# Half of the expert weights summed in DRAM and multiplied in by GpSimd, with the top-k in four rounds

## The chip, the cores and the metric

One core of one Trainium2 chip runs the kernel. The metric is the device time of one execution in microseconds (us), as the median of several runs. The engines are TensorE (PE; its weight loads are listed as PEld), VectorE (DVE), ScalarE (ACT), GpSimd (POOL) and SyncE (SP, which issues most transfers).

## The reference

A trunk of two layers on 256 tokens of width 1024, all float32. Each layer has a mixing part (an input projection of 50 blocks of 128 columns, a gated linear recurrence, differential attention, sliding-window attention, gates and an output projection) and then the expert part, which the change is about:

```python
q = (h @ w_q).reshape(T, 8, 2, 128)                      # 8 heads, two halves
scores = einsum('thcd,hckd->thck', q, sub_keys)          # 128 keys for each half
s1, i1 = top_k(scores[:, :, 0], 16);  s2, i2 = top_k(scores[:, :, 1], 16)
cand_s, cand_i = s1 + s2 (all pairs), 128 * i1 + i2      # 256 candidates a head
top_s, pos = top_k(cand_s, 16);  idx = cand_i[pos];  g = softmax(top_s)
out[t] = sum over heads and 16 picks of g * gelu(h[t] . u[idx]) * v[idx]   # 16384 experts
```

The kernel doesn't gather experts. It computes gelu(h . u) for all 16384 experts and all tokens, multiplies each by the weight that the token gives to the expert (zero for nearly all), and multiplies the result with all of v.

## The kernel before

All weights come as one stream of 1 MB pairs of blocks (128 rows x 1024 columns each), loaded by SyncE into `raw`, which has two slots (`load_pairs`, line 220). ScalarE copies each half block rounded into `w_hi` (line 251), VectorE subtracts to get `w_lo` (line 264), and TensorE multiplies three times for each product (lines 282 to 284, or 297 to 299), so that float32 precision is kept. The ring of `w_hi` and `w_lo` holds two blocks. Every engine has one program in order, written out by hand; semaphores order the engines, and each engine has `split_hi` or `split_lo` of the next block before its own work for this one.

The expert part (`peer_*`) of a layer goes in these stages:

- 16 query blocks, and the scores of both halves for 16 units (one unit is one head of one half of the tokens, with 128 tokens on the partitions).
- The U stage: 128 blocks of u. TensorE multiplies block after block, 24 matmuls of 256 columns each. ScalarE applies gelu and writes the slices of `A` (128 partitions x 128 blocks x 256 tokens; line 1216). Between the blocks VectorE does the top-k: for each unit the best 16 of two lists of 128 keys, over two blocks each (lines 1317 to 1330); then the candidate sums, once for all units (lines 1346 and 1347, 18 instructions); then for each unit the best 16 of 50 candidates and their indices, over four blocks each (lines 1359 to 1383); then one softmax (lines 1387 to 1404). For its exponential ScalarE loads a table and then the gelu table again (lines 1254 and 324).
- The picks are transposed by TensorE after 112 blocks (line 1471), so that tokens lie along the columns.
- The one-hot stage, once U is over: 64 groups of four tokens. VectorE compares the first index with an iota (line 1421) and makes two of the four weighted one-hot rows of the second index (line 1425); ScalarE makes the other two (lines 1264 and 1273). TensorE multiplies the two (line 1480), which gives every token's 128x128 weights in PSUM, and VectorE multiplies them into `A` (line 1431, `weigh`).
- The V stage: 128 blocks of v, with `A` as the stationary operand, split like the weights (lines 388 and 392). ScalarE's first split of `A` waits for the last group.

GpSimd does masks and the powers of the norms: `norm_pool` (line 350), and in the mixing part, after the last head's sink values (line 562), the power over 16 columns for the norm of the differential heads (line 565). VectorE waits for that power in the loop over the branch blocks (line 963).

At the start of the first layer SyncE also builds a table of relative positions in DRAM (`rel_hankel`, eight transfers of 384 rows of 1 KB, line 431), between loads of the stream.

Of the kernel before, what the change touches and what calls it, by code (L numbers as in the profile page):

```python
# [23 lines left out]
F32 = mybir.dt.float32  # L24
# [17 lines left out]
N_GROUPS = SEQ // 4  # L42
# [25 lines left out]
C_ID, C_IOTA, N_CST = 0, 128, 256  # L68
# [9 lines left out]
PAIR_RANKS = sum(n > 1 for n in CAND_N)  # L78

# [57 lines left out]
def trunk(nc, stream, vecs, cst, rel_bias, bucket_onehot, lam_consts, final_g, diff_lambda, sinks,  # L137
# [6 lines left out]
    with top:  # L144
# [31 lines left out]
        halfpow = sb(top, "halfpow", [P, 16])  # L176
        bank = [top.enter_context(nc.psum_tensor(f"bank{i}", [P, 512], F32)) for i in range(8)]
# [3 lines left out]
        hankel = nc.dram_tensor("rel_hankel", (N_BIAS, P, SEQ), F32, kind="Internal").ap()  # L181

# [30 lines left out]
        lists_in, lists_top, lists_out = flag("lists_in", 0, 16), flag("lists_top", 0, 16), flag("lists_out", 0, 2)  # L213
        cand_done, cand_in, cand_top = flag("cand_done", 0, 1), flag("cand_in", 0, TT * PEER_HEADS + 1), flag("cand_top", 0, TT * PEER_HEADS)
        soft_in, soft_out, routed = flag("soft_in", 0, 1), flag("soft_out", 0, 1), flag("routed", 0, 1)
# [234 lines left out]
        with ExitStack() as part:  # L450
# [95 lines left out]
            def mix_gpsimd(pool, layer):  # L546
                for m in range(16):
# [14 lines left out]
                    pool.tensor_copy(prob(s, 1)[:, :, 2 * P:2 * P + 1], ns).then_inc(sink_in.sem, 1)  # L562

# [558 lines left out]
        with ExitStack() as part:  # L1122
# [4 lines left out]
            picks_t = sb(part, "picks_t", [P, 4, SEQ])  # L1127
# [4 lines left out]
            whole = sb(part, "whole", [P, TT, P], I32)  # L1132
# [6 lines left out]
            FREE = 112  # L1139
# [3 lines left out]
            flat = A[:, 112:128, :].rearrange("p a b -> p (a b)")  # L1143
            UNITS = TT * PEER_HEADS
# [10 lines left out]
            B_U, B_V = N_WQ, N_WQ + N_U  # L1155
            def peer_sync(sp, layer):
# [26 lines left out]
            def peer_scalar(act, ch, layer):  # L1183
# [17 lines left out]
                def lists_from_top(p, s):  # L1201

                    act.wait_ge(lists_top.sem, lists_top.base + p + 1)
                    act.activation(s16[:, bass.ds(p * 2, 2), :], best[:, s, :, :], ACT.Copy)
                    return act.activation(i16[:, bass.ds(p * 2, 2), :], best_at[:, s, :, :], ACT.Copy)

                def stage_lists(p, s):
                    act.activation(lists[:, s, :, :], score[:, bass.ds(p * 2, 2), :], ACT.Copy).then_inc(lists_in.sem, 1)
                act.wait_ge(sc_read.sem, sc_read.base + 8)
                stage_lists(0, 0)  # L1210
                stage_lists(1, 1)
# [8 lines left out]
                plain(0, 2)  # L1220
                with act.Fori(0, 7) as n:
                    for i in range(4):
                        k, ring = n * 4 + (2 + i), (B_U + 2 + i) % 4
                        split_hi(act, k + (B_U + 1), (ring + 1) % 4)
                        if i % 2 == 0:
                            s = i // 2
                            lists_from_top(n * 2 + s, s)
                            stage_lists(n * 2 + (2 + s), s)
                        read_gelu(k, ring)
                for k in range(30, 36):  # L1230
                    ring = (B_U + k) % 4
                    split_hi(act, B_U + k + 1, (ring + 1) % 4)
                    if k in (30, 32):
                        lists_from_top((k - 2) // 2, (k - 2) // 2 % 2).then_inc(lists_out.sem, 1)
                    if k == 35:
                        act.wait_ge(cand_done.sem, cand_done.base + 1)
                        act.activation(lists[:, 0, 0, 0:N_CAND], cand[:, 0, :], ACT.Copy).then_inc(cand_in.sem, 1)
                    read_gelu(k, ring)
                with act.Fori(0, UNITS - 1) as n:
                    for i in range(4):  # L1240
                        k, ring = n * 4 + (36 + i), (B_U + 36 + i) % 4
                        split_hi(act, k + (B_U + 1), (ring + 1) % 4)
                        if i == 3:
                            act.wait_ge(cand_top.sem, cand_top.base + n + 1)
                            act.activation(one(sel_s[:, bass.ds(n, 1), :]), best[:, 0, 0, :], ACT.Copy)
                            act.activation(lists[:, 0, 0, 0:N_CAND], one(cand[:, bass.ds(n + 1, 1), :]), ACT.Copy).then_inc(cand_in.sem, 1)
                        read_gelu(k, ring)
                plain(96, 4)
                split_hi(act, B_U + 101, (B_U + 101) % 4)
                act.wait_ge(cand_top.sem, cand_top.base + UNITS)  # L1250
                act.activation(sel_s[:, UNITS - 1, :], best[:, 0, 0, :], ACT.Copy).then_inc(cand_in.sem, 1)
                read_gelu(100, (B_U + 100) % 4)
                act.wait_ge(soft_in.sem, soft_in.base + 1)
                act.activation(sel_s, sel_s, ACT.Exp).then_inc(soft_out.sem, 1)
                table_of(act, ch, ACT.Gelu_apprx_tanh)
                plain(101, FREE - 101)
# [27 lines left out]
                src = lambda k: one(A[:, bass.ds(k, 1), :])  # L1284
                act.wait_ge(g_read.sem, g_read.base + N_GROUPS)
# [9 lines left out]
            def peer_vector(dve, ch, layer):  # L1295
# [9 lines left out]
                with dve.Fori(0, 8) as n:  # L1305
                    dve.sem_clear(s_top)
                    for s in range(2):
                        done = 6 * s
# [4 lines left out]
                        half = lambda j: split_half(dve, n * 4 + (B_U + 1 + 2 * s + j // 2), (1 + 2 * s + j // 2) % 4, j % 2)  # L1313
                        dve.wait_ge(lists_in.sem, lists_in.base + n * 2 + (s + 1))
# [20 lines left out]
                split_half(dve, B_U + 33, 1, 0)  # L1335
                dve.wait_ge(lists_out.sem, lists_out.base + 2)
                for i in range(PAIR_RANKS + 1):
                    m = CAND_N[i] if i < PAIR_RANKS else TOPK - PAIR_RANKS
                    o = CAND_OFF[i]
                    if i < PAIR_RANKS:  # L1340
                        s1, s2 = spread(s_pair[:, :, 0, i:i + 1], 2, m), s_pair[:, :, 1, 0:m]
                        i1, i2 = spread(i_pair[:, :, 0, i:i + 1], 2, m), i_pair[:, :, 1, 0:m]
                    else:
                        s1, s2 = s_pair[:, :, 0, i:TOPK], spread(s_pair[:, :, 1, 0:1], 2, m)
                        i1, i2 = i_pair[:, :, 0, i:TOPK], spread(i_pair[:, :, 1, 0:1], 2, m)
                    dve.tensor_tensor(cand[:, :, o:o + m], s1, s2, ALU.add)
                    ins = dve.scalar_tensor_tensor(out=cand_i[:, :, o:o + m], in0=i1, scalar=float(KEYS), in1=i2, op0=ALU.mult, op1=ALU.add)
                    if i == PAIR_RANKS:
                        ins.then_inc(cand_done.sem, 1)
                    elif i < 7:  # L1350
                        split_half(dve, B_U + 33 + (i + 1) // 2, (1 + (i + 1) // 2) % 4, (i + 1) % 2)

                val, rest, big, at = lists[:, 0, 0, 0:N_CAND], again[:, 0, 0:N_CAND], best[:, 0, 0, :], best_at[:, 0, 0, :]
                with dve.Fori(0, UNITS) as n:
                    dve.sem_clear(s_top)
                    half = lambda j: split_half(dve, n * 4 + (B_U + 37 + j // 2), (1 + j // 2) % 4, j % 2)
                    dve.wait_ge(cand_in.sem, cand_in.base + n + 1)
                    half(0)
                    dve.max(big[:, 0:8], val).then_inc(s_top, 1)
                    half(1)  # L1360
                    dve.wait_ge(s_top, 1)
                    dve.max_index(at[:, 0:8], big[:, 0:8], val)
                    dve.match_replace(rest, big[:, 0:8], val, TAKEN).then_inc(s_top, 1)
                    half(2)
                    dve.wait_ge(s_top, 2)
                    dve.max(big[:, 8:16], rest).then_inc(s_top, 1)
                    half(3)
                    dve.wait_ge(s_top, 3)
# [37 lines left out]
                for j in range(4, 24):  # L1406
                    half(j)
# [5 lines left out]
                with dve.Fori(0, 4) as n:  # L1413
                    for i in range(4):
                        split_lo(dve, n * 4 + (B_U + 113 + i), (i + 1) % 4)
# [190 lines left out]
```

## Time and profile before

| What | us |
|---|---|
| median of 3 runs (lowest, highest) | 2602.56 (2602.34, 2605.15) |
| the profiled execution | 2601.39 |
| its span in the profile | 2599.2 |
| TensorE, VectorE, ScalarE, GpSimd busy | 2428.6, 1764.0, 1557.0, 28.6 |
| share of the chain that ended last | TensorE 80%, VectorE 10%, ScalarE 4%, DMA 2% |

The chain is followed back from the last instruction: at each step to what released it, or to the instruction before it on its engine. An engine that is busy for much of the span may still be waited for by nobody. Matmuls are pipelined, so their listed lengths overlap.

### The profile page before, as it was taken

The page shows a single profiled execution, that of the slowest core. Times are in us where ns is not written, and L with a number is a line of the kernel's source. Part 1 is how long each engine was busy: PE and PEld are TensorE (multiplying, and loading weights), DVE is VectorE, ACT ScalarE, POOL GpSimd, SP SyncE. Part 2 cuts the span into 40 slices and gives each one's busy share as a digit, 9 for nine tenths or more (in the row PEclk, how much of TensorE's full clock was granted, in tenths as well). Part 3 has the DMA queues.
Part 4 walks back from the last instruction along what each step waited for, and adds up shares of the span by engine and source line. Part 5 has one row for each costly group of instructions (what it writes and reads, how often), then busy time and mean ns, then how long its engine had stood idle before and what let it go on. Part 6 is the DMA issues. An engine that isn't in the chain of part 4 may idle for free.

```text
span 2599.2 us, 53634 instructions
## 1 busy us (share of the span) xinstructions
PE 2428.6 (93%) x16770; PEld 2236.2 (86%) x16770; DVE 1764.0 (68%) x4132; ACT 1557.0 (60%) x3530; POOL 28.6 (1%) x96
## 2 busy tenths in 40 slices
PE   7898989999999679999999989999999996899998
PEld 7788889999999568888889978899999985688887
DVE  4557775687764986666656667748777659866666
ACT  4476755555554875555556676556555558655555
POOL 0000100000000000000000001000000000000000
PEclk9999999999999999999999999999999999999999
DMA  5544445455545005555544543444555430255554
GB/s 187 168 167 145 147 146 178 157 183 178 185 170 179 16 36 192 194 193 193 194 162 169 171 141 125 172 163 166 190 178 179 177 145 0 83 192 194 193 193 170
DMA packets 116278, 413.66 MB, mean 159 GB/s; under 512 B 7860, under 2 KB 18028, under 8 KB 115948
## 3 DMA queue, kind: packets, MB, share of 16 engines
q1 hardware_dynamic: 116204, 412.73, 45.8%
q8 instruction: 40, 0.66, 0.1%
q14 instruction: 34, 0.28, 0.0%
HBM read 411.09 MB, written 4.23 MB: 160 GB/s over the span
## 4 chain that ended last, share of the span: by engine, by line
PE 80%; DVE 10%; ACT 4%; issue 3%; DMA 2%; DVEq 1%; POOL 0%; ACTq 0%; SPq 0%; POOLq 0%
PE bank L282 16%; PE bank L284 15%; PE bank L283 15%; PE bank L297 9%; PE bank L298 9%; PE bank L299 9%; DVE hot L1421 3%; DMA raw<-stream 2%; DVE w_lo L264 2%; DVE hot L1425 1%; ACT w_hi L251 1%; DVE A L1431 1%; ACT L324 1%; PE bank L374 1%; PE bank L1041 1%
## 5 line engine op out<-in xcount | busy, mean ns | idle before, releaser
L264 DVE TENSOR_TENSOR w_lo<-raw,w_hi 128x512 fp32r<-128x512 f32 x1512 | 1028.0, 689 | 759.4 <-ACT w_hi L251 747.1
L251 ACT ACTIVATE w_hi<-raw 128x512 fp32r<-128x512 f32 x1512 | 905.6, 626 | 395.8 <-PE bank L299 307.6
L282 PE MATMUL bank<-h_hi,w_hi 128*128 128x256 f32 x3360 | 965.5, 287 | 26.3 <-DVE w_lo L264 24.7
L283 PE MATMUL bank<-h_lo,w_hi 128*128 128x256 f32 x3360 | 955.3, 284 | 0.0
L284 PE MATMUL bank<-h_hi,w_lo 128*128 128x256 f32 x3360 | 954.9, 284 | 0.0
L282 PEld LDWEIGHTS bank<-h_hi,w_hi 128*128 128x128 f32 x3360 | 648.8, 193 | 36.8 <-DVE w_lo L264 28.4
L283 PEld LDWEIGHTS bank<-h_lo,w_hi 128*128 128x128 f32 x3360 | 649.4, 193 | 0.5
L284 PEld LDWEIGHTS bank<-h_hi,w_lo 128*128 128x128 f32 x3360 | 649.2, 193 | 0.0
L297 PE MATMUL bank<-w_hi,a_hi 128*128 128x512 f32 x1088 | 423.7, 389 | 8.3 <-issue 5.0
L299 PE MATMUL bank<-w_hi,a_lo 128*128 128x512 f32 x1088 | 423.3, 389 | 0.0
L298 PE MATMUL bank<-w_lo,a_hi 128*128 128x512 f32 x1088 | 423.3, 389 | 0.0
L1216 ACT ACTIVATE A<-bank 128x256 f32 (+1 forms) x256 | 98.1, 383 | 340.6 <-PE bank L284 340.6
L297 PEld LDWEIGHTS bank<-w_hi,a_hi 128*128 128x128 f32 x1088 | 204.2, 188 | 51.5 <-issue 5.3
L299 PEld LDWEIGHTS bank<-w_hi,a_lo 128*128 128x128 f32 x1088 | 204.2, 188 | 42.3
L298 PEld LDWEIGHTS bank<-w_lo,a_hi 128*128 128x128 f32 x1088 | 204.2, 188 | 42.3
L1480 PE MATMUL bank<-hot 128*128 128x128 f32 x1024 | 144.6, 284 | 78.2 <-DVE hot L1425 70.0
L1480 PEld LDWEIGHTS bank<-hot 128*128 128x128 f32 x1024 | 125.7, 191 | 97.0 <-issue 76.6
L282 PE MATMUL bank<-o_hi,w_hi 128*128 128x256 f32 x384 | 111.2, 290 | 11.0 <-DVE o_lo L910 7.0
L1273 ACT ACTIVATE hot<-picks,picks_t 128x128 f32<-128x128 f32 x256 | 111.7, 483 | 4.3 <-PE bank L1480 1.6
L283 PE MATMUL bank<-o_lo,w_hi 128*128 128x256 f32 x384 | 107.9, 281 | 0.0
L284 PE MATMUL bank<-o_hi,w_lo 128*128 128x256 f32 x384 | 107.8, 281 | 0.0
L392 DVE TENSOR_TENSOR a_lo<-A,a_hi 128x256 fp32r<-128x256 f32 x256 | 107.1, 418 | 1.0 <-ACT a_hi L388 1.0
(186 smaller groups left out, 1976.6 us busy)
## 6 DMA issues: line engine op xcount, KB each, us to landing
raw<-stream SPq DMA_DIRECT2D x378, 1024.0 KB, 4.8
hank<-rel_hankel SPq DMA_DIRECT2D x16, 256.0 KB, 2.7
rel_hankel<-rel_line SPq DMA_DIRECT2D x8, 384.0 KB
hank<-rel_hankel SPq DMA_DIRECT2D x16, 128.0 KB, 2.0
A<-subkeys SPq DMA_DIRECT2D x2, 1024.0 KB, 4.9
x<-x_in SPq DMA_DIRECT2D x2, 512.0 KB, 3.9
pr<-lru_w SPq DMA_DIRECT2D x2, 512.0 KB, 7.6
out<-x SPq DMA_DIRECT2D x4, 256.0 KB, 2.0
```

The source lines that it names most:

```text
L251: act.activation(w_hi[:, (ring % 2) * 2 + k, :], raw[:, slot, sub, 512 * k:512 * k + 512], ACT.Copy).then_inc(w_hi_done, 1)
L264: dve.tensor_tensor(w_lo[:, q, :], raw[:, slot, sub, 512 * k:512 * k + 512], w_hi[:, q, :].bitcast(F32), ALU.subtract).then_inc(w_parts, 1)
L282: pe.matmul(ps, hi, rhs_hi(4 * k + c), start=first, stop=False)
L283: pe.matmul(ps, hi, rhs_lo(4 * k + c), start=False, stop=False)
L284: ins = pe.matmul(ps, lo, rhs_hi(4 * k + c), start=False, stop=last)
L297: pe.matmul(ps, hi, w_hi[:, q, :], start=first, stop=False)
L298: pe.matmul(ps, hi, w_lo[:, q, :], start=False, stop=False)
L299: return pe.matmul(ps, lo, w_hi[:, q, :], start=False, stop=last)
L392: dve.tensor_tensor(a_lo[:, a, :], src(k), a_hi[:, a, :].bitcast(F32), ALU.subtract).then_inc(a_parts.sem, 1)
L1216: act.activation(one(A[:, bass.ds(k, 1), :]), bank[ring % 2][:, 0:SEQ], ACT.Gelu_apprx_tanh).then_inc(up_read.sem, 1)
L1273: ins = act.activation(hot[:, s, 1, k, :], dist[:, s, k - 1, :], ACT.Relu, scale=picks_t[:, 3, bass.ds(t, 1)], bias=picks_t[:, 2, bass.ds( ...
L1480: ins = pe.matmul(bank[2 + s][:, P * k:P * k + P], hot[:, s, 0, k, :], hot[:, s, 1, k, :], start=True, stop=True)
```

## The change

The tokens 0 to 127 and 128 to 255 are now treated differently.

- For tokens 128 to 255 everything stays as it was, with 32 groups instead of 64.
- For tokens 0 to 127 each weight is added by an indirect DMA of GpSimd into a cleared DRAM tensor `spread_w` (128 x 128 x 128): for each head and each of its 16 ranks one transfer adds 128 values, one from each partition, at 128 computed addresses. The next head's transfers wait until all of the head before have landed. After the U stage GpSimd fetches `spread_w` in 16 tiles of 512 KB, four ahead, into the space of `h_hi` and `h_lo`, and multiplies each into its part of `A`. ScalarE's first split of `A` waits for the 16 multiplications too.
- The tensor is cleared in the mixing part of each layer by 16 DMAs of GpSimd of 512 KB each, which stand ahead of the power of line 565 in its program.
- The top-k goes in rounds of 2, 2, 4 and 8 units. The first three rounds are the eight heads of tokens 0 to 127. Each round has its lists (2 blocks a unit), its candidate sums (2 blocks), its best candidates (4 blocks a unit) and its softmax with both table loads (2 blocks). At the end of a round ScalarE also stages the first two lists of the next.
- The picks of the last round are ready later: transposes come after 118 blocks instead of 112.

```diff
-N_GROUPS = SEQ // 4
+N_GROUPS = P // 4
+ROUND_HEADS = (2, 2, 4, 8)
+BUILD_BLOCKS, SOFT_BLOCKS = 2, 2
+ROUND_AT = [6 * ROUND_UNIT[r] + (BUILD_BLOCKS + SOFT_BLOCKS) * r for r in range(N_ROUNDS)]
...
+                if layer == 0:
+                    pool.memset(zeros[:], 0.0).then_inc(zeros_set, 1)
+                    pool.wait_ge(zeros_set, 1)
+                for i in range(16):
+                    pool.dma_start(spread_w[layer][8 * i:8 * i + 8].rearrange("e (a b) t -> (e a) (b t)", a=16).rearrange("p (n f) -> p n f", f=512),
+                                   spread(zeros[:].rearrange("p (n f) -> p n f", n=1), 1, 2)).then_inc(cleared.sem, 16)
 
                 pool.wait_ge(on_sum.sem, on_sum.base + 1)
                 pool.tensor_tensor(orstd, oss, halfpow[:, 0:16], ALU.pow).then_inc(on_pow.sem, 1)
...
+            def peer_gpsimd(pool, layer):
+
+                cells = spread_w[layer].rearrange("a b (t o) -> (a b t) o", o=1)
+                pool.wait_ge(cleared.sem, cleared.base)
+                for h in range(PEER_HEADS):
+                    if h in ROUND_UNIT:
+                        pool.wait_ge(mass_done.sem, mass_done.base + ROUND_UNIT.index(h) + 1)
+                    if h:
+                        pool.wait_ge(scattered.sem, scattered.base + 16 * TOPK * h)
+                    for r in range(TOPK):
+                        pool.indirect_dma_start(cells, bass.IndirectOffsetOnAxis(ap=cell_at[:, h, r:r + 1], axis=0), mass[:, h, r:r + 1], None,
+                                                compute_op=ALU.add).then_inc(scattered.sem, 16)
+                pool.wait_ge(scattered.sem, scattered.base + 16 * P)
+                pool.wait_ge(up_read.sem, up_read.base + 2 + B_V)
+
+                def fetch(i):
+                    pool.dma_start(spread_tile[i % 4], spread_w[layer][:, 8 * i:8 * i + 8, :]).then_inc(spread_in[i % 4].sem, 16)
+                for i in range(4):
+                    fetch(i)
+                for i in range(16):
+                    pool.wait_ge(spread_in[i % 4].sem, spread_in[i % 4].base + 16 * (i // 4 + 1))
+                    part_a = A[:, 8 * i:8 * i + 8, 0:P]
+                    pool.tensor_tensor(part_a, part_a, spread_tile[i % 4], ALU.mult).then_inc(spread_done.sem, 1)
+                    if i + 4 < 16:
+                        pool.wait_ge(spread_done.sem, spread_done.base + i + 1)
+                        fetch(i + 4)
...
             def peer_scalar(act, ch, layer):
...
+                    split_hi(act, B_U + end + 1, (B_U + end + 1) % 4)
+                    act.wait_ge(cand_top.sem, cand_top.base + ROUND_UNIT[r] + heads)
+                    act.activation(sel_s[:, heads - 1, :], best[:, 0, 0, :], ACT.Copy).then_inc(cand_in.sem, 1)
+                    if r + 1 < N_ROUNDS:
+                        stage_lists(r + 1, 0)
+                        stage_lists(r + 1, 1)
+                    read_gelu(end, (B_U + end) % 4)
+                    act.wait_ge(soft_in.sem, soft_in.base + r + 1)
+                    act.activation(sel_s[:, 0:heads, :], sel_s[:, 0:heads, :], ACT.Exp).then_inc(soft_out.sem, 1)
+                    table_of(act, ch, ACT.Gelu_apprx_tanh)
...
+                act.wait_ge(spread_done.sem, spread_done.base + 16)
                 act.wait_ge(g_read.sem, g_read.base + N_GROUPS)
                 part_hi(act, src, 0, 0)
...
             def peer_vector(dve, ch, layer):
...
+                for r in range(N_ROUNDS):
+                    best_lists(r)
+                    candidates(r)
+                    best_candidates(r)
+                    tail = B_U + ROUND_AT[r] + 6 * ROUND_HEADS[r] + BUILD_BLOCKS + 1
+                    half = lambda j: split_half(dve, tail + j // 2, (tail + j // 2) % 4, j % 2)
                     half(0)
+                    soft_sum = soft_terms(r)
                     half(1)
+                    if r < N_ROUNDS - 1:
+                        mine = slice(ROUND_UNIT[r], ROUND_UNIT[r + 1])
+                        dve.tensor_scalar(cell_at[:, mine, :], sel_i[:, 0:ROUND_HEADS[r], :], float(P), consts[:, C_ROW:C_ROW + 1], ALU.mult, ALU.add)
+                        half(2)
+                        half(3)
+                        soft_weights(r, soft_sum, mass[:, mine, :]).then_inc(mass_done.sem, 1)
...
-                    a = A[:, :, bass.ds(g * 4, 4)]
+                    a = A[:, :, bass.ds(g * 4 + P, 4)]
```

`best_lists`, `candidates`, `best_candidates`, `soft_terms` and `soft_weights` hold the instructions of lines 1317 to 1404, for the units of one round; `candidates` has four `w_lo` halves between its 18 instructions where there were eight.

## Rows read from the trace of the kernel before

**Rows 1.** The page: busy us of each engine, and the chain's shares.
```profile
PE 2428.6 (93%) x16770; PEld 2236.2 (86%) x16770; DVE 1764.0 (68%) x4132; ACT 1557.0 (60%) x3530; POOL 28.6 (1%) x96
PE 80%; DVE 10%; ACT 4%; issue 3%; DMA 2%; DVEq 1%; POOL 0%; ACTq 0%; SPq 0%; POOLq 0%
```
**Rows 2.** Stretches: busy us (instructions) by engine, granted clock, DMA share, GB/s.
```profile
484.00:573.00 89.00, 89.00 (x744) 89.00 (x743) 75.50 (x302) 52.10 (x136) 0.00 (x0) 1.00 0.54 186
590.00:760.00 170.00, 170.00 (x1419) 170.00 (x1419) 127.70 (x298) 88.96 (x206) 0.00 (x0) 1.00 0.52 180
760.00:772.00 12.00, 9.44 (x72) 9.24 (x71) 8.15 (x17) 7.55 (x14) 0.00 (x0) 0.92 0.42 163
849.00:957.00 108.00, 72.67 (x504) 60.97 (x504) 107.05 (x252) 95.34 (x251) 0.00 (x0) 1.00 0.00 0
```
**Rows 3.** Chain of waits in the one-hot stage, second layer: start, us, what.
```profile
2186.04 0.69 DVE hot L1421
2189.47 0.69 DVE hot L1421
```
**Rows 4.** GpSimd's memsets and copies by line; timelines; a VectorE product by line.
```profile
L551 POOL MEMSET hank<- x16: 144/144/146, 184.1 to 1536.7; 64x64 f32 x16
L555 POOL MEMSET hank<- x16: 197/198/198, 262.8 to 1596.4; 64x128 f32 x16
L562 POOL COPY pr<-small x16: 180/186/722, 263.4 to 1597.1; 128x2 f32<-128x2 f32 x16
...
263.39 0.66 POOL L562 COPY pr<-small 128x2 f32<-128x2 f32 x1
263.31 0.69 DVE L264 TENSOR_TENSOR w_lo<-raw,w_hi 128x512 fp32r<-128x512 f32 x1 [1.54 <-ACT w_hi L251]
...
L963 DVE TENSOR_TENSOR o_own<-o_own,small x4: 1217/1217/1218, 339.7 to 1624.9; 128x1024 f32<-128x1024 f32 x4
```
**Rows 5.** DMA issues (KB, median us to landing); one line's issue in ns.
```profile
raw<-stream SPq DMA_DIRECT2D x378, 1024.0 KB, 4.8
hank<-rel_hankel SPq DMA_DIRECT2D x16, 128.0 KB, 2.0
x<-x_in SPq DMA_DIRECT2D x2, 512.0 KB, 3.9
small<-sinks SPq DMA_DIRECT2D x2, 8.0 KB, 6.0
...
L527 SPq DMA_DIRECT2D hank<-rel_hankel x16: 359/360/371, 260.1 to 1592.8; - x16
```
**Rows 6.** Timelines of GpSimd and VectorE around the power; the stretch before it.
```profile
316.26 0.19 POOL L562 COPY pr<-small 128x2 f32<-128x2 f32 x1
330.04 3.28 POOL L565 TENSOR_TENSOR small<-small,halfpow 128x16 f32<-128x16 f32 x1 [13.59 <-DVE small L950]
339.70 1.22 DVE L963 TENSOR_TENSOR o_own<-o_own,small 128x1024 f32<-128x1024 f32 x1
316.00:340.00 24.00, 21.20 (x186) 19.16 (x187) 17.55 (x52) 17.98 (x44) 3.67 (x4) 1.00 0.26 89
```
**Rows 7.** Timeline of ScalarE and chain of waits around the softmax.
```profile
764.13 0.38 ACT L1216 ACTIVATE A<-bank 128x256 f32<-128x256 f32 x1 [1.35 <-PE bank L284]
...
769.53 0.39 PE bank L282
773.07 0.21 PE bank L284
```
**Rows 8.** Candidate sums by form in the U stage; ScalarE's wait for them.
```profile
L1346 DVE TENSOR_TENSOR A<-A 128x32 f32<-128x32 f32 x3 | 0.6, 186 | 0.0
ACT hot L1237 <- DVE A L1347: 1.7, 1, 1.7
```
**Rows 9.** Waits and landings of the stream from 40 to 130 us, beside rel_hankel.
```profile
ACT w_hi L251 <- DMA raw<-stream: 22.2, 7, 3.8
DMA to landing us min/median/max: 4.8/11.6/12.3
```

More of the change, by code:

```diff
@@ L78 @@
 PAIR_RANKS = sum(n > 1 for n in CAND_N)
+ROUND_HEADS = (2, 2, 4, 8)
+N_ROUNDS = len(ROUND_HEADS)
+ROUND_UNIT = [sum(ROUND_HEADS[:r]) for r in range(N_ROUNDS)]
+BUILD_BLOCKS, SOFT_BLOCKS = 2, 2
+ROUND_AT = [6 * ROUND_UNIT[r] + (BUILD_BLOCKS + SOFT_BLOCKS) * r for r in range(N_ROUNDS)]
 def spread(ap, dim, n):
@@ L1131, in trunk @@
             best_f = sb(part, "best_f", [P, TOPK])
-            whole = sb(part, "whole", [P, TT, P], I32)
+            whole = sb(part, "whole", [P, P], I32)
             diag_peer = picks[:, 0, :, :]
@@ L1155, in trunk @@
             B_U, B_V = N_WQ, N_WQ + N_U
+            spread_tile = [one_tile.bitcast(F32).rearrange("p (k t) -> p k t", t=P)
+                           for one_tile in [part_tile[:, 4 * i:4 * i + 4, :].rearrange("p c s -> p (c s)") for part_tile in (h_hi, h_lo) for i in range(2)]]
+            def peer_gpsimd(pool, layer):
[22 more added lines that the diff above has]
+                        fetch(i + 4)
             def peer_sync(sp, layer):
@@ L1239, in peer_scalar @@
[L1239 to L1247, printed above, removed]
@@ L1302, in peer_vector, with best_lists @@
                 blocks_loop(dve, 1, N_WQ - 1, ahead)
-                with dve.Fori(0, 8) as n:
+                def best_lists(r):
                     dve.sem_clear(s_top)
-                    for s in range(2):
-                        done = 6 * s
+                    for u in range(ROUND_HEADS[r]):
+                        s, done = u % 2, 6 * u
+                        at_blk = B_U + ROUND_AT[r] + 1 + 2 * u
                         val = [lists[:, s, c, :] for c in range(2)]
@@ L1353, in peer_vector, with candidates @@
[L1353 to L1357, printed above, removed]
+                def candidates(r):
+                    heads = ROUND_HEADS[r]
+                    at = B_U + ROUND_AT[r] + 2 * heads + 1
+                    split_half(dve, at, at % 4, 0)
+                    dve.wait_ge(lists_out.sem, lists_out.base + 2 * r + 2)
+                    for i in range(PAIR_RANKS + 1):
+                        m = CAND_N[i] if i < PAIR_RANKS else TOPK - PAIR_RANKS
+                        o = CAND_OFF[i]
+                        if i < PAIR_RANKS:
+                            s1, s2 = spread(s_pair[:, 0:heads, 0, i:i + 1], 2, m), s_pair[:, 0:heads, 1, 0:m]
+                            i1, i2 = spread(i_pair[:, 0:heads, 0, i:i + 1], 2, m), i_pair[:, 0:heads, 1, 0:m]
+                        else:
+                            s1, s2 = s_pair[:, 0:heads, 0, i:TOPK], spread(s_pair[:, 0:heads, 1, 0:1], 2, m)
+                            i1, i2 = i_pair[:, 0:heads, 0, i:TOPK], spread(i_pair[:, 0:heads, 1, 0:1], 2, m)
+                        dve.tensor_tensor(cand[:, 0:heads, o:o + m], s1, s2, ALU.add)
+                        ins = dve.scalar_tensor_tensor(out=cand_i[:, 0:heads, o:o + m], in0=i1, scalar=float(KEYS), in1=i2, op0=ALU.mult, op1=ALU.add)
+                        if i == PAIR_RANKS:
+                            ins.then_inc(cand_done.sem, 1)
+                        elif i in (1, 3, 5):
+                            j = (i + 1) // 2
+                            split_half(dve, at + j // 2, (at + j // 2) % 4, j % 2)
@@ L1407, in peer_vector @@
+                for j in range(4, 16):
                     half(j)
@@ L1469, in peer_tensor @@
                 for i in range(3):
-                    for t in range(TT):
-                        ins = pe.transpose(bank[4 + i][:, P * t:P * t + P], picks[:, i, t, :], ident)
-                    ins.then_inc(rt_done.sem, 1)
+                    pe.transpose(bank[4 + i][:, 0:P], picks[:, i, 1, :], ident).then_inc(rt_done.sem, 1)
                 blocks_loop(pe, B_U + FREE, N_U - FREE, body)
@@ L1509, in _ @@
                     norm_pool(pool)
+                    peer_gpsimd(pool, layer)
                 begin(DEPTH, False)
```

218 lines of the change are left out of this document (113 added, 105 removed).

## The prediction

> **What bounds the kernel now.** I read the shares of the chain of waits first: TensorE holds 80% of the span and VectorE 10% [rows 1]. Then I cut one layer's expert part (first layer, 476 to 1306 us) into stretches [rows 2]. In the U stretch (484 to 760, the build of the candidates between the two rows shown) TensorE is busy in every microsecond while VectorE is busy 75 to 85% and ScalarE 52 to 59%; the stream of weights needs half of the DMA engines. Between 849 and 957 it is the other way round: VectorE 107.05 of 108.00 us, TensorE 72.67, no DMA at all. There VectorE builds one-hot tables and multiplies weights into A, 64 groups of four tokens, and V cannot start before the last. The chain there is VectorE: its first instruction of every second group starts 3.43 us after the one before [rows 3], so 1.71 us a group. V after it is the stream through TensorE again. The change takes half of the groups out of the stretch that VectorE bounds and gives their work to GpSimd, which stands idle: 28.6 us busy in the whole span [rows 1].
>
> **What goes.** 32 of 64 groups: 32 x 1.71 = 54.8 us a layer; as many stay. What stands in their place is GpSimd's own path, which V now waits for as well.
>
> **GpSimd's path after U.** It waits for U's end (tiles lie over h_hi and h_lo), fetches sixteen tiles of 512 KB, four ahead, and multiplies each into A (128x1024).
> - One multiplication: no row has it. A write alone: memsets of 64 and 128 columns take 144 and 198 ns [rows 4], 0.84 ns a column, so 1024 columns in one pass take 0.95 us; two reads and a write one after the other take three passes, 2.8 us. VectorE does this shape in 1.22 us [rows 4]. I take two passes, 2.0 us. [...] The Trainium skill (GPSIMD Engine Reference, Elementwise) measures 4497 ns for 2048 columns of a two-input add; by that my estimate would be 2.25 us, and the path 4 us longer.
> - One issue of a DMA on GpSimd: SyncE's issues take 0.36 us, a 128 KB tile lands 2.0 us after its issue [rows 5]. I take 1.3 us, between the two.
> - Landing of 512 KB: 3.9 us [rows 5].
> Path: 1.3 + 3.9 for the first tile, 12 x (2.0 + 1.3 + 0.2 for semaphores), 4 x 2.0, in all 55.2 us. The bytes are no limit: in U 0.54 of the DMA engines carry 186 GB/s [rows 2], 2.9 us a MB at full share, so 8.4 MB need 24 us and find the DMA empty.
> VectorE's half and GpSimd's path are thus equal, but they hinder each other. In this trace a 128x2 copy on GpSimd takes 0.19 us, and 0.66 us where it starts inside VectorE's w_lo subtraction, which has two SBUF inputs; it ends when that ends [rows 4]. Of a group's 1.71 us the one-hot compare (0.68, two SBUF inputs) is such a piece [rows 3]. I add 7 us, between 0 and 16 x 2.0 = 32. Stage: 55.2 + 0.5 + 7 = 63 instead of 108, **gain 45 us a layer**.
>
> **What it costs in U.**
> - Softmax runs four times instead of once, each with two table loads. The chain shows what one costs: ScalarE reads a block at 764.13, loads two tables, and TensorE restarts at 769.53; it then runs at 0.21 us a matmul instead of 0.12 until 773.7, the lower of its two levels (1.2 of 2.4 GHz), and the granted clock of the stretch is 0.92 [rows 2, 7]. 72 matmuls instead of 100 in 760 to 772 are 3.4 us, the eight slow ones after it 0.7: 4.1 us. The two copies that stage the next round have the form of that read (128x256, 0.38 us) and fall into the 1.35 us that ScalarE waited before it [rows 7]. Three more: **12.3 us**. Bounds: 3 x 2.6 (idle alone) and 3 x 5.4 (no work ahead).
> - Building candidates: four times 18 instructions in two blocks instead of once in four. Small ones take 0.186 us [rows 8], 18 of them 3.4 us, and four w_lo halves 2.8 us: 6.2 us in two blocks of 24 x 0.12 = 2.88 us, so 0.4 late, with a block of w_lo ready ahead. I take 1 us for each extra: **3 us**, from 0 to 7 (the 1.7 us that ScalarE waited here [rows 8], four times).
> - Clearing: 16 DMA issues on GpSimd stand ahead of its power for the norm of the differential heads. GpSimd is free at 316.45, the power starts at 330.04 and ends at 333.32, VectorE uses it at 339.70 [rows 6]: 13.6 + 6.4 = 20 us of cover. At 1.3 us, 16 issues and the memset take 21.5: **2 us**; at 0.36 nothing, at 2.0 us 13 us, and VectorE's w_lo is queued behind that wait. The 8.4 MB (24 us of the engines) meet a DMA share of 0.26 in the 24 us from 316 [rows 6], and most of them fit there.
> - Scatter: 128 indirect DMAs of 128 four-byte elements, beside the stream. The nearest row is the building of rel_hankel: beside 8 DMAs of 384 rows the stream made ScalarE wait 22.2 us [rows 9], 0.93 us for 128 rows. That bound is 119 us a layer; zero is the other, as a pair of blocks lasts 5.76 us and its load lands in 4.8 [rows 5]. Those rows lay ahead of the stream in its own queue; these are in another and 256 times smaller in bytes (4 against 1024 a row), so I stay near zero: **5 us**.
> - Will the scatter be over when U ends? Heads 0-1 are ready after block 16 (476 + 16 x 2.88 + 4 = 526), U ends at 847 + 15 = 862: 336 us, less 8 waits between heads of 2.0, for 128 issues. So 2.5 us each are covered. The rows bound one by 0.36 (an issue) and 6.0 us (128 rows of 64 bytes from issue to landing) [rows 5]; I take 2.0, as the 128-row tile lands, and cost it at nothing.
> - The 2048 fewer columns of transposes and picks are under 1 us.
>
> **Sum.** 45 - 12.3 - 3 - 2 - 5 = 22.7 us a layer, 45.4 for two. The profiled execution took 2601.39 (2599.2 span and 2.2 around it), 1.2 under the median of 2602.56; from the median, **2557 us**. Its own range, by the bounds of multiplication, issues and hindrance: 2520 to 2590.
>
> **Rivals.**
> - *The scatter is late* (slower side). Beyond 2.5 us an indirect DMA, each microsecond costs 128 us a layer, all of it ahead of the fetches, with every engine idle; from 2.68 us the gain is gone. At 3.0 us it is 64 us late: 2602.6 + 2 x (64 - 22.7) = 2685 us. For it: the landings of small pieces in this trace, 2.0 to 6.0 us, and a GpSimd that also waits for VectorE's two-input work, which fills half of U. Against it: only between heads is a landing waited for.
> - *The elements disturb the stream.* At a third of the rel_hankel bound, 40 us a layer instead of 5: 2627 us. For it: loads beside those rows landed after 11 to 12 us [rows 9]. Against it: the DMA engines are half free in U.
> - *GpSimd and VectorE take turns.* Each multiplication holds the one-hot compare back for its whole length: 54.8 + 32 = 87 us, gain 21 instead of 45: 2605 us, no gain. For it: the stretched copy [rows 4]. Against it: in 2.0 us VectorE has 1.03 us of one-input work a group to do, and GpSimd's issues leave it room. The Trainium skill (SBUF — State Buffer, Who interferes with whom) calls it an exclusive lock, which a VectorE instruction with two SBUF inputs and a GpSimd instruction that reads SBUF hold for their whole length; by that rule this rival, or half of it, would come. The trace agrees as far as the copy that took 0.66 instead of 0.19 us; no run here shows VectorE waiting for GpSimd.
>
> **Chances.** The forecast 59%, late scatter 24%, disturbed stream 9%, turns 8%. What this kernel's measurement can tell from no change is about 0.2%, 5 us. Faster 0.60, within 0.05, slower 0.35: of the late scatter and the disturbed stream nearly all is slower, the turns fall on both sides. Range: from 2515 (stage at VectorE's 55 us, stream undisturbed) up to 2660, which takes in the disturbed stream, the turns and a scatter of up to 2.9 us; what is left out is about 0.03 below and 0.16 above.
>
> **What would show it.** In the stretches of the changed kernel: from the last U matmul to the first V matmul 60 to 66 us instead of 110, VectorE about 55 busy in it, GpSimd's 16 multiplications at 2.0 us; four ScalarE table pairs a layer with 4 us of TensorE each; indirect DMAs spaced by 2 us, the last landing before U's end; raw loads near 4.8 us. It is wrong if the last indirect DMA lands after U's end, if the raw loads in U take above 8 us, or if w_lo in the mixing part waits for GpSimd's power by more than 5 us.

## The result: 2594.11 us, 0.33% faster where 1.7% was forecast

| | before | after |
|---|---|---|
| median of six runs (lowest, highest), us | 2602.45 (2601.1, 2605.15) | 2594.11 (2591.75, 2597.2) |
| the profiled execution, us | 2601.39 | 2597.2 |
| its span, us | 2599.2 | 2595.4 |

The ratio is 0.9967, with a 95% interval of 0.9955 to 0.9980: a small gain, but clear of the noise. The forecast was 2557. The profiled execution of the changed kernel is the slowest of its six, so its trace shows a gain of 4 us where the medians show 8.

The page of the changed kernel: busy time of each engine, the chain's shares, and three transfers (count, KB, median us to landing). Against [rows 1], GpSimd has gone from 28.6 to 576.8 us, and TensorE still holds 80% of the chain, VectorE 9% instead of 10%.

```profile
PE 2388.9 (92%) x16252; PEld 2200.5 (85%) x16252; DVE 1741.7 (67%) x4020; ACT 1475.5 (57%) x3298; POOL 576.8 (22%) x449
...
spread_w<-zeros POOLq DMA_DIRECT2D x32, 512.0 KB, 14.7
h_hi<-spread_w POOLq DMA_DIRECT2D x16, 512.0 KB, 3.8
h_lo<-spread_w POOLq DMA_DIRECT2D x16, 512.0 KB, 3.8
```

Cut into stages by the chain of waits (the last `x` addition of a mixing part and of V, the last matmul of U, the last `weigh`; the query blocks between the mixing part and U, 65.8 us, and 67.3 in the first layer after, are left out), the two traces compare so:

| us | layer 1 before | after | layer 2 before | after |
|---|---|---|---|---|
| mixing part up to its last `x` addition | 410.0 | 413.6 | 386.4 | 390.7 |
| U stretch | 371.0 | 380.3 | 371.0 | 380.4 |
| from U's end to the last `weigh` | 112.1 | 96.1 | 112.1 | 96.0 |
| V | 348.1 | 348.1 | 347.4 | 347.5 |

So the stage after U, which was to shrink by 45 us, shrank by 16, and U and the mixing part took most of that back. Stretches of the first layer after the change (bounds, length, then busy us by engine in the order of the page, granted clock, DMA share, GB/s):

```profile
816.00:861.00 45.00, 45.00 (x370) 44.91 (x369) 20.24 (x34) 21.45 (x45) 2.05 (x2) 0.98 0.54 177
861.00:914.00 53.00, 15.50 (x66) 13.16 (x64) 51.50 (x33) 16.82 (x45) 46.24 (x32) 0.54 0.53 167
914.00:957.00 43.00, 29.59 (x192) 25.22 (x192) 41.44 (x96) 32.28 (x84) 0.48 (x1) 0.93 0.00 0
957.00:1305.00 348.00, 346.73 (x1530) 287.20 (x1531) 220.17 (x385) 201.13 (x384) 0.00 (x0) 1.00 0.55 190
```

The third and the second line are to be read together. In 43 us without GpSimd VectorE does 96 instructions; in 53 us beside GpSimd it does 33, and is listed busy in 51.50 of them. It isn't idle, and yet it gets little done: its instructions are long. (TensorE has 66 matmuls in that stretch, and its granted clock there is 0.54, so it is at the lower of its two levels, 1.2 of 2.4 GHz, for most of it; the chain of waits stands on VectorE.) The two engines side by side, in timelines of the changed kernel (start, us, line, operation, count); first GpSimd:

```profile
862.13 1.22 POOL L1197 DMA_DIRECT2D h_hi<-spread_w  x2 [43.77 <-ACT A L1270]
...
876.04 2.36 POOL L1203 TENSOR_TENSOR A<-A,h_lo 128x1024 f32<-128x1024 f32 x1
878.69 0.57 POOL L1197 DMA_DIRECT2D h_lo<-spread_w  x1 [0.30 <-POOL A L1203]
879.28 2.35 POOL L1203 TENSOR_TENSOR A<-A,h_hi 128x1024 f32<-128x1024 f32 x1
881.93 0.58 POOL L1197 DMA_DIRECT2D h_hi<-spread_w  x1 [0.30 <-POOL A L1203]
882.53 2.37 POOL L1203 TENSOR_TENSOR A<-A,h_hi 128x1024 f32<-128x1024 f32 x1
```

and VectorE, with the chain of waits at the last four products under it:

```profile
865.45 0.68 DVE L1514 TENSOR_TENSOR hot<-consts,picks_t 128x512 f32<-128x512 f32 x1
...
876.01 2.95 DVE L1514 TENSOR_TENSOR hot<-consts,picks_t 128x512 f32<-128x512 f32 x1
878.88 3.10 DVE L1518 TENSOR_SCALAR hot<-consts,picks_t 128x128 f32<-128x128 f32 x2
881.91 0.67 DVE L1524 TENSOR_TENSOR A<-A,bank 128x512 f32 x1
882.50 2.95 DVE L1514 TENSOR_TENSOR hot<-consts,picks_t 128x512 f32<-128x512 f32 x1
...
904.86 9.99 DVE hot L1518 x2
...
952.33 0.68 DVE hot L1514
```

The compare that takes 0.68 us before the first product and after the last (0.69 in [rows 3]) takes 2.95 beside one: it starts just ahead of the product of 876.04 and ends 0.56 us after it. The pair of one-hot rows, one SBUF input each and 0.60 us for both without GpSimd, takes 3.10 and ends 0.35 us after its product. It is the first row that is held; it starts 0.40 us ahead of the product, while GpSimd still issues a fetch, and alone it would have been over before the product began. What holds it in that time isn't shown; an issue by itself doesn't, as the pairs beside the first four issues, from 862.13 on, take 0.60 to 0.62 us. The second row and `weigh`, whose second input is in PSUM, fall into the issue between two products and keep their 0.33 and 0.67 us. (No `weigh` of this run lies beside a product; in `e2_lazy_quarters` below, one lies at 868.39 inside two products and takes 0.69.) While GpSimd works at its cycle of 3.25 us a tile (2.36 product, 0.58 issue, 0.31 between), VectorE gets a group done in 6.5 us instead of 1.71. Where no fetch is left to issue, the last four products follow each other and one pair waits 9.99 us through all of them. After that the groups go at 1.71 us.

### The profile page after: what moved, and what is told of

It is laid out like the page before. It is cut to its first block, busy times and chain, and to the rows that moved or that the text cites. A ratio compares the mean times of both kernels' runs of the same rounds, so it can differ in the third digit from the quotient of the medians.

```text
span 2595.4 us, 50606 instructions
## 1 busy us (share of the span) xinstructions
PE 2388.9 (92%) x16252; PEld 2200.5 (85%) x16252; DVE 1741.7 (67%) x4020; ACT 1475.5 (57%) x3298; POOL 576.8 (22%) x449
## 4 chain that ended last, share of the span: by engine, by line
PE 80%; DVE 9%; ACT 5%; DMA 3%; issue 3%; DVEq 1%; POOL 0%; SPq 0%; ACTq 0%; POOLq 0%
PE bank L295 16%; PE bank L296 15%; PE bank L297 15%; PE bank L310 9%; PE bank L312 9%; PE bank L311 9%; DVE hot L1518 3%; DMA raw<-stream 3%; DVE w_lo L277 2%; DVE hot L1514 2%; ACT w_hi L264 2%; ACT L337 1%; PE bank L387 1%; DVE A L1524 1%; PE bank L1061 1%
## 5 line engine op out<-in xcount | busy, mean ns | idle before, releaser
L1191 POOL DMA_INDIRECT spread_w<-mass,cell_at x256 | 430.1, 1680 | 370.0 <-issue 205.7
L1270 ACT ACTIVATE A<-bank 128x256 f32<-128x256 f32 (+1 forms) x256 | 98.2, 383 | 334.6 <-PE bank L297 334.6
L363 POOL TENSOR_TENSOR rstd<-ms,halfpow 128x1 f32<-128x1 f32 x10 | 5.5, 552 | 964.2 <-DVE ms L356 964.2
L1571 PE MATMUL bank<-hot 128*128 128x128 f32 x512 | 89.3, 329 | 101.4 <-DVE hot L1518 95.9
L1571 PEld LDWEIGHTS bank<-hot 128*128 128x128 f32 x512 | 76.1, 228 | 114.7 <-issue 102.8
```

The lines of the kernel that those rows point to most:

```text
L1191: pool.indirect_dma_start(cells, bass.IndirectOffsetOnAxis(ap=cell_at[:, h, r:r + 1], axis=0), mass[:, h, r:r + 1], None, compute_op=ALU.a ...
L1270: act.activation(one(A[:, bass.ds(k, 1), :]), bank[ring % 2][:, 0:SEQ], ACT.Gelu_apprx_tanh).then_inc(up_read.sem, 1)
L1571: ins = pe.matmul(bank[2 + s][:, P * k:P * k + P], hot[:, s, 0, k, :], hot[:, s, 1, k, :], start=True, stop=True)
```

## The experiments

All ratios are to the kernel before, run on the same chip in the same series; its median there was 2602.45 to 2604.65.

**1. The product cut to one column.** Fetches, waits and scatter stay.

```diff
-pool.tensor_tensor(part_a, part_a, spread_tile[i % 4], ALU.mult)
+pool.tensor_tensor(A[:, 8 * i, 0:1], A[:, 8 * i, 0:1], spread_tile[i % 4][:, 0, 0:1], ALU.mult)
```


> GpSimd's 16 multiplications a layer are cut to one column each, so tokens 0 to 127 stay unweighted; clears, scatter, fetches and semaphores stay. Theory 'exclusion' (a multiplication in GpSimd keeps VectorE from every instruction with SBUF inputs for its whole length, so the stage after U is GpSimd's 52 us plus what is left of VectorE's 55): the stage falls from 96 to 57 us, the time from 2594 to about 2516. Rival 'fetch' (the 8.4 MB a layer that GpSimd fetches, and the descriptors it writes for them, are what slows VectorE in that stage): the stage stays near 96 us and the time within 8 us of 2594.

Measured: 2518.84 us (2513.41 to 2519.96), ratio 0.9673 [0.9657, 0.9689]. Sixteen products of 2.36 us, 37.8 us a layer, are 75 us in the end, so they stood on the path with their whole length; the rival that put the time on the fetches falls, as all of them, with their issues, are still there. The stage from U's end to the last `weigh` lasts 58.0 us. In VectorE's timeline the lines of the compare and the rows are short again:

```profile
881.64 0.69 DVE L1514 TENSOR_TENSOR hot<-consts,picks_t 128x512 f32<-128x512 f32 x1
882.24 0.60 DVE L1518 TENSOR_SCALAR hot<-consts,picks_t 128x128 f32<-128x128 f32 x2
```

**2. Which half of a product holds which instruction: a copy, then writes alone.**

```diff
-pool.tensor_tensor(part_a, part_a, spread_tile[i % 4], ALU.mult)
+pool.tensor_copy(part_a, spread_tile[i % 4])     # e4_copy: one read, one write
+pool.memset(part_a, 0.5)                         # e3_write_only: a write
+pool.memset(spread_tile[i % 4], 0.5)             # e9_write_tile: the same write, elsewhere
```


> Each multiplication is replaced by a copy of the fetched tile into A (one read, one write of 128x1024), so tokens 0 to 127 hold the weights alone. 'Exclusion': the copy holds compare and rows as the product does, for as long as the copy lasts; at about 1 to 1.3 us a copy and 0.9 us of issue and semaphore between two, the stage is 57 + 16 x 1.2 = 76 us, 2554 in all. Rival 'fetch': 96 and 2594.

> Each multiplication is replaced by a memset of the same 128x1024 columns, which reads nothing; the values for tokens 0 to 127 are lost. If only GpSimd's reading of SBUF excludes VectorE: the compare (two SBUF inputs) keeps 0.68 us and the stage is 57 us, 2516 in all. If its writing does too, for one-input instructions: the pairs of weighted one-hot rows (0.60 us for two) stretch towards the memset's 1 us, 16 x 1 us at most: stage 57 to 73, 2516 to 2548. Rival 'fetch': 96 and 2594.

> Leaves out the product: GpSimd overwrites the fetched tile with a constant (128x1024, 0.97 us as in e3_write_only) and A keeps the second half's values unmultiplied, so what follows computes on the data of e1_no_product. Theory (the slow second layer of e3_write_only came from its data, not from the writing): both layers now go as its first layer did, where x was ready 32.6 us earlier than in the changed kernel, so 2594 less 65, 2529, within 2515 to 2540; the compare of the one-hot stage stays at 0.68 us and the pair of rows stretches to some 1.7 us once a write. Rival (GpSimd's writes themselves slow what comes later): 2618 again, with raw loads of 9 us and more in the second layer's U.

Measured: copy 2550.19 us and write into `A` 2617.71 us, one execution each; write into the tile 2530.15 (2522.04 to 2533.26), ratio 0.9704 [0.9683, 0.9726]. The stage after U lasts 96 us with the product, 73.5 and 73.8 in the two layers with the copy, 64.6 and 65.9 with the write into the tile, and 58 with the product of one column. The copy came as expected: GpSimd's copy and VectorE's two instructions, from their timelines in that run.

```profile
881.65 1.05 POOL L1203 COPY A<-h_hi 128x1024 f32<-128x1024 f32 x1
883.53 1.05 POOL L1203 COPY A<-h_lo 128x1024 f32<-128x1024 f32 x1
881.68 1.58 DVE L1514 TENSOR_TENSOR hot<-consts,picks_t 128x512 f32<-128x512 f32 x1
883.18 1.75 DVE L1518 TENSOR_SCALAR hot<-consts,picks_t 128x128 f32<-128x128 f32 x2
```

Beside a copy of 1.05 us the compare and the pair each grow by 0.9 to 1.15 us. Beside a write alone, in `e9_write_tile`:

```profile
882.30 0.97 POOL L1203 MEMSET h_lo<- 128x1024 f32 x1
884.10 0.97 POOL L1203 MEMSET h_lo<- 128x1024 f32 x1
882.73 0.68 DVE L1514 TENSOR_TENSOR hot<-consts,picks_t 128x512 f32<-128x512 f32 x1
883.33 1.83 DVE L1518 TENSOR_SCALAR hot<-consts,picks_t 128x128 f32<-128x128 f32 x2
884.44 0.72 DVE L1514 TENSOR_TENSOR hot<-consts,picks_t 128x512 f32<-128x512 f32 x1
```

the pair still grows (1.83), and the compares don't: the one of 882.73 lies beside the first write for most of its length and takes 0.68, the one of 884.44 beside the second 0.72, and that is the longest of all 64 compares of the run. So GpSimd's read holds back the instruction with two SBUF inputs, its write the pair with one input, and a product, with both, holds back both. The Trainium skill (SBUF — State Buffer, Who interferes with whom) has two rules for it: a VectorE instruction with two SBUF inputs contends with a GpSimd instruction that reads SBUF and not with one that only writes, and a `tensor_scalar` in a 2-port mode contends with GpSimd. The traces of the copy and of the writes agree with both, as far as they go: in which mode the one-hot rows run, no row here tells.

The write into `A` missed its expectation in the second layer alone. Its first layer went as expected (`x` ready at 1272.78 us, 1305.40 in the changed kernel), but its second U stretch shows a DMA share of 0.86 at 134 GB/s, where the changed kernel has 0.62 at 176 between the same bounds:

```profile
1767.00:2144.00 377.00, 310.24 (x2312) 305.58 (x2312) 213.98 (x659) 157.87 (x369) 213.59 (x128) 0.90 0.86 134
```

A stretch as long that holds most of the second U of `e9_write_tile`:

```profile
1700.00:2077.00 377.00, 366.50 (x3011) 365.28 (x3010) 264.46 (x793) 206.22 (x475) 216.16 (x128) 0.99 0.61 170
```

It writes as much, for as long, and both of its layers go alike, so a write of that length isn't the cause. What is left is the data that the second layer computes on, and with them the addresses that the indirect DMAs add to, or something in that one execution; neither was tried, and the cause stays open.

**3. The products moved into V.** There VectorE has room: in the last row of the stretches after, it is busy 220 of 348 us. GpSimd multiplies tile i while V works on tile i-1, in pieces of 128x256 or whole.

```diff
+for q in range(4):                               # e2_lazy_quarters; one piece in e10_lazy_whole
+    if i:
+        pool.wait_ge(a_hi_done.sem, a_hi_done.base + 8 * (i - 1) + 2 * q + 1)
+    part_a = A[:, 8 * i + 2 * q:8 * i + 2 * q + 2, 0:P]
+    pool.tensor_tensor(part_a, part_a, spread_tile[i % 4][:, 2 * q:2 * q + 2, :], ALU.mult)
...
-act.wait_ge(spread_done.sem, spread_done.base + 16)
+act.wait_ge(spread_done.sem, spread_done.base + 4)      # then 4 more ahead of every eighth block of V
```


> The multiplications are moved: tile 0 after U as now, tile i in four pieces of 128x256 columns while V works on the eight blocks before it; ScalarE's split of A waits for a tile when it comes to it. Nothing is left out. 'Exclusion': the stage falls to about 60 us; in V VectorE is busy 220 of 346 us and is held 16 x 2.4 = 38 us more, in pieces of 0.6 us, so V grows by 0 to 8 us a layer: 2594 - 2 x 36 + (0 to 16) = 2522 to 2538. Rival 'fetch': the first four fetches alone stay in the stage, which falls as well, but V then carries the other twelve and grows by what the stage loses: 2575 to 2594.

> Computes everything: as e2_lazy_quarters, but each product is one instruction of 128x1024 in V instead of four of 128x256. Theory (it is the sum of the products' time that VectorE loses, and V leaves VectorE that room): 2525 as e2_lazy_quarters, within 2518 to 2532. Rival (a hold of 2.36 us in one piece makes VectorE's a_lo or w_lo late for TensorE, a hold of 0.93 us does not): up to 1.4 us for each of 30 products, 2567.

Measured: in quarters 2525.33 (2522.78 to 2526.77), ratio 0.9693 [0.9677, 0.9710]; whole 2573.34 (2569.51 to 2574.05), 0.9881 [0.9865, 0.9898]. The quarters give what the forecast had hoped for and more, though the products take longer in all (64 x 0.93 = 59.5 us a layer for 37.8): the stage after U is 59 to 60 us, and V 2.5 and 4.0 us longer than in the changed kernel. For the whole products the theory missed by 48 us and its rival (2567) came within 6; V is 26 us longer in each layer. VectorE's subtraction `a_lo`, two SBUF inputs and 0.42 us alone, in the quarters' timeline, and with whole products, where TensorE's next matmul stands under it:

```profile
985.33 0.42 DVE L405 TENSOR_TENSOR a_lo<-A,a_hi 128x256 fp32r<-128x256 f32 x1
988.07 0.97 DVE L405 TENSOR_TENSOR a_lo<-A,a_hi 128x256 fp32r<-128x256 f32 x1
```
```profile
989.94 2.61 DVE L405 TENSOR_TENSOR a_lo<-A,a_hi 128x256 fp32r<-128x256 f32 x1
...
992.69 0.49 PE L310 MATMUL bank<-w_hi,a_hi 128*128 128x512 f32 x1 [1.34 <-DVE a_lo L405]
```

TensorE's last matmul before that one started at 990.96, and the next would have followed after 0.23 us, at 991.19. Unhindered, `a_lo` would have ended at 990.36: it has 0.8 us of lead. The 0.55 us that a quarter adds fit into it; the 2.2 us that a whole product adds do not, and TensorE stands still for 1.34 us. Who waited for line 405, and how long and often, in the two runs (quarters above):

```profile
PE bank L310: 4.7, 5
```
```profile
PE bank L310: 43.7, 36
```

**4. The costs in U and the mixing part, one at a time.**

```diff
-ROUND_HEADS = (2, 2, 4, 8)
+ROUND_HEADS = (4, 4, 8)                         # e5_rounds448: one round less (FREE = 114)
...
-for r in range(TOPK):
-    pool.indirect_dma_start(cells, ...)
+pool.sem_inc(scattered.sem, 16 * TOPK)          # e7_no_scatter
...
-for i in range(16):
-    pool.dma_start(spread_w[layer][8 * i:8 * i + 8]..., ...)
+for m in range(16): ...; clear(m - 1)           # e6_clear_spread: one clear after each head
```


> The changed kernel with rounds of 4, 4 and 8 heads instead of 2, 2, 4 and 8 (transposes after 114 blocks). Theory 'softmax stops' (the U stretch grew from 371.0 to 380.3 us because of three more softmaxes of about 3.1 us each): one fewer, U 377, the time 6 us under 2594: 2588. The scatter starts about 33 us later and at 36.5 us a head ends near 850, still before U's end. Rival 'scatter' (its elements slow the stream): U stays at 380, and a scatter that ends late would add to it: 2594 to 2600.

> The 128 indirect DMAs a layer are left out (the tensor stays zero, so tokens 0 to 127 get no expert output); clears, rounds, fetches and multiplications stay. 'Softmax stops': U stays at 380 us and the time within 4 us of 2594. Rival 'scatter': U falls by what the elements cost, 5 us a layer by my prediction: 2584.

> The 16 clears of a layer are issued one after each attention head instead of in one run. Theory 'burst' (the mixing part grew by 3.6 and 4.3 us because a load of the stream behind the 16 clears took 9.9 us to land): the load is back near 5 us and the mixing part near its old length, 2594 - 8 = 2586. Rival 'bytes' (8.4 MB cost the same wherever they lie): 2594. Other side: a clear of 512 KB beside the bias tiles of the heads makes VectorE or GpSimd late there: up to 16 x 0.5 us a layer more, 2602.

Measured: one round less 2589.76 (2582.79 to 2596.43), 0.9935 [0.9922, 0.9947]; no scatter 2589.18 (2587.69 to 2590.55), 0.9938 [0.9923, 0.9952]; clears spread 2587.27 (2583.8 to 2592.75), 0.9935 [0.9921, 0.9948]. By the medians they lie 4.4, 4.9 and 6.8 us under the 2594.11 of the changed kernel, by the ratios (0.9967 there) 7.5 to 8.3 us, in part because the kernel before took 2604.2 us beside these runs. Where the time went is read from the stages of the traces.

U lasts 380.3 and 380.4 us in the changed kernel, 378.1 in both layers with one round less, 378.9 and 380.4 without the scatter. So a round costs 2.2 to 2.3 us a layer, and the scatter nothing that can be seen: the kernel of experiment 1, which has it, also lasts 378.9 in both layers. What TensorE waits for in the first U, in all, how often, and longest, in the kernel before, the changed kernel and the one without the scatter:

```profile
PE bank L282 <- DVE w_lo L264: 4.0, 2, 2.6
```
```profile
PE bank L295 <- DVE w_lo L277: 10.0, 5, 2.3
```
```profile
PE bank L295 <- DVE w_lo L277: 10.0, 5, 2.3
```

These are the start of U and the softmax stops, one before and four after, and nothing else. The rest is TensorE's clock. After some stops TensorE runs 15 to 17 matmuls at 0.21 us instead of 0.12, the lower of its two levels, which costs 1.6 us; after others it doesn't. Before the change it did so after the one stop. In the changed kernel's first layer it does so after three of four stops, the first of them but not the second:

```profile
528.00:570.00 42.00, 42.00 (x341) 42.00 (x341) 31.14 (x103) 20.92 (x51) 31.79 (x19) 0.96 0.63 175
578.00:653.00 75.00, 75.00 (x628) 75.00 (x627) 58.68 (x182) 39.86 (x97) 54.92 (x34) 1.00 0.66 182
```

(The third number from the end is the granted clock.) 6.0 us more of waits and 3.2 more of slow matmuls are 9.2 of the 9.3 us by which U grew. Where U lasts 378.9 us, the clock falls after two stops of four; with one round less it falls after all three that are left. What decides this was not tried. Most of what the run without the scatter gained lies elsewhere: its first mixing part is 3.3 us shorter, with the same clears in one burst.

How the burst costs is in the changed kernel's timeline of GpSimd and in its chain of waits:

```profile
318.38 11.62 POOL L581 DMA_DIRECT2D spread_w<-zeros  x16 [0.31 <-POOL zeros L578]
332.14 3.31 POOL L585 TENSOR_TENSOR small<-small,halfpow 128x16 f32<-128x16 f32 x1 [2.14 <-DVE small L970]
```
```profile
341.96 9.90 DMA raw<-stream
```

The sixteen issues take 0.73 us each and the power starts 2.1 us later than before [rows 6], which nobody feels. But a load of the weights, 4.8 us elsewhere [rows 5], lands after 9.90 us beside the clears, and the chain stands on it. With the clears spread, no load is in the chain there, and the two mixing parts last 411.3 and 387.8 us, 2.3 and 2.9 less than with the burst.

**5. Together.** Quarters in V with the clears spread, and that with rounds of 4, 4 and 8.

> Computes everything: e2_lazy_quarters with one clear after each head of the mixing part, rounds of 2, 2, 4 and 8 heads as in the changed kernel. If the clears' cost in e2_lazy_quarters is what e6_clear_spread gave back (6.8 us): 2518. If only its first layer was late (x at 415.97 us there, at 411.26 in e6_clear_spread; the second mixing part lasted 386.2 us, as in the kernel before): 2521. No theory puts it above 2526.

> Multiplications moved into V in pieces of 256 columns, rounds of 4, 4 and 8, clears among the heads. If the gains add: 2525 (the run with the moved multiplications) - 6 - 8 = 2511. If the scatter, which starts later, ends after U, V's first tile waits for it, though VectorE's 55 us after U cover that: at most 2517.

Measured: 2524.96 (2523.01 to 2526.31), ratio 0.9696 [0.9679, 0.9712]; with three rounds 2519.45 (2511.97 to 2527.31), 0.9669 [0.9651, 0.9688]. The first missed its expectation and is no faster than the quarters alone, so the 6.8 us that the spread clears gave the changed kernel were not there to be had: the quarters' second mixing part already lasted 386.2 us, as before the change, with the burst in it and a load of 8.92 us. What the burst costs differs from kernel to kernel: in the traces of nine with it the first mixing part lasts 410 to 416 us and the second 386 to 391 (410.0 and 386.4 before the change), in three with the clears spread 410 to 413 and 386 to 388. That it hangs on where the burst meets the stream is likely, not shown. The second computes all that the reference asks for and is the fastest kernel here that does, 85 us under the kernel before; it stayed 8 us behind its expectation. Against the trace of the quarters, U gives back the 6 us that were expected, the mixing parts 5.8 of the 8, and V takes 3.3 more.

## Why the prediction was wrong

It was right on the direction. One term failed by enough to miss the time, the hindrance between GpSimd and VectorE; the costs were sized 8 to 9 us a layer too high, which by luck took that much off the miss.

- **The stage after U (63 us forecast, 96 measured).** GpSimd's own path was well sized: 862.13 to 914.48 is 52.3 us, forecast 55.2 (the product 2.36 us for 2.0, an issue 0.58 for 1.3, a landing 3.8 for 3.9). The Trainium skill (GPSIMD Engine Reference, Elementwise) measures 4497 ns for a two-input add of 2048 columns; the estimate from it, 2.25 us, is nearer to the trace than the two passes of the forecast. The step that failed is the 7 us on top. It took the two paths as work side by side and the longer one as the stage, with a little friction. In fact the stage is close to their sum: 32 x 1.71 = 54.8 us of groups, 16 x 2.36 = 37.8 of products, 2.7 of edges (as before: 112.1 less 64 x 1.71), together 95.3 of the 96.1. So the friction is 40 us where 7 stood. (The stage before the change, counted the same way, was 112 us; the 108 of the forecast left out its edges.)
- **Why it was sized so.** The stretched copy of [rows 4] was read rightly as an exclusion, but only the compare was taken to suffer. "In 2.0 us VectorE has 1.03 us of one-input work a group to do" was the argument against the rival that they take turns, and the pair of one-input rows is excluded as well (3.10 us for 0.60). What is left free of a group, the second row and `weigh`, is done in the issue between two products. The rival had 8% and 87 us; it named the mechanism, and with 2.36 us a product its sum gives 92.6, without edges. Its 2605 us lies nearer to the result than the forecast, but not for its reasons alone: its gain of 21 us was 5 too large, its costs 8 to 9 too high.
- **Costs in U (20.3 us a layer forecast, 9.3 measured).** Three more rounds, softmax and build, were put at 15.3 us. By experiment 4 they are all of the 9.3, 3.1 a round: the new stops leave TensorE idle for some 2.1 us each where the one before had 2.6, one of the four isn't followed by the slow clock, and no wait for the build is seen. The scatter was put at 5 us, and no cost of it is seen. The last indirect DMA is issued at 816.81 us, 44 us ahead of U's end, and they follow each other at 2.0 us, as forecast: the late scatter, the largest rival with 24%, fell by its condition, and so did the disturbed stream: no load stands in the chain of waits in U.
- **The clears (2 us a layer, 3.6 to 4.3 by the table).** The size was near, the place wrong: the forecast priced the wait for GpSimd's power and took the DMA engines as free at a share of 0.26 [rows 6]; the load that they delay was not in the sum.
- **The sum.** 45 of gain became 16, 22.3 of costs in U and the mixing part became 13 to 14 (1.5 us more lie between the mixing part and U of the first layer). That leaves 2 us a layer in the traces, 4 by the medians, where 22.7 were forecast.

## What to carry to other kernels

Before work is moved to GpSimd because it stands idle, list the operands of every VectorE instruction beside it. Here those with two SBUF inputs and the `tensor_scalar` rows were held, the two engines' times added up, and an idle engine was no spare one. Work moved there pays in a stage where VectorE has slack, and in pieces no longer than the lead of VectorE's results over the engine that waits for them: here pieces of 0.93 us made V 2.5 to 4 us longer, pieces of 2.4 to 2.6 us 26 us. A share of free DMA engines says nothing about a burst: ask which load of the stream lands beside it.

## What the runs showed of the hardware

- GpSimd's reads and writes hold back different VectorE instructions: the 128x512 compare with two SBUF inputs went from 0.68 to 1.58 us beside a copy and stayed at 0.72 or less beside writes alone; two 128x128 one-input rows went from 0.60 to 1.83 beside writes.
- An accumulating indirect DMA of 128 single elements holds GpSimd for 1.55 us at least and follows the one before after 2.0 on average; 128 of them beside the stream cost TensorE nothing that can be seen (U of 380.3 and 380.4 us with them, 378.9 and 380.4 without, 378.9 twice with them in experiment 1).
- Stops of TensorE of 2.0 to 2.3 us were followed in some cases by 15 to 17 matmuls at 0.21 us instead of 0.12 (granted clock 0.96 in the 42 us behind) and in others not (1.00 in 75 us).
- In one execution of one kernel the same 128 indirect DMAs came with a DMA share of 0.86 and a U stretch that was slower throughout, on other data; the cause stays open.
